# Two transformer blocks on one core: in the second block's attention, the older head's transposes and their copies go to the front of the round

### What does this kernel compute?

```python
def softmax_with_sink(logits, sink):
    full = jnp.concatenate([logits, jnp.broadcast_to(sink, logits.shape[:-1] + (1,))], axis=-1)
...
        s_ctx = jnp.einsum('bqgrd,bkgd->bgrqk', qb, kc).astype(F32) * scale
        s_win = jnp.einsum('bqgrd,bkgd->bgrqk', qb, kb).astype(F32) * scale
        s_win = jnp.where(valid, s_win, -jnp.inf)
        p = softmax_with_sink(jnp.concatenate([s_ctx, s_win], axis=-1), sink).astype(v.dtype)
        return (jnp.einsum('bgrqk,bkgd->bqgrd', p[..., :C], vc)
                + jnp.einsum('bgrqk,bkgd->bqgrd', p[..., C:], vb))
...
    sc = jnp.einsum('bqgrd,bkgd->bgrqk', qc, kc).astype(F32) * scale
    pc = softmax_with_sink(sc, sink).astype(vc.dtype)
    oc = jnp.einsum('bgrqk,bkgd->bqgrd', pc, vc).reshape(b, C, Q_DIM)
```

### What does the change do?

In TensorE's stream and in ScalarE's stream the part that belongs to head i-2 (transposes on TensorE, their copies on ScalarE) moves from the end of the round to its beginning. The round then is: transposes of head i-2, scores of head i, product with the values of head i-4. No instruction is added or taken away, and VectorE's stream is as it was.

```diff
--- before.py
+++ after.py
@@ -1095,12 +1095,12 @@
                 done(ins)
 
             for i in range(NHQ + 4):
+                if 2 <= i < NHQ + 2:
+                    turn_p2(i - 2)
                 if i < NHQ:
                     logits2(i)
                 if i >= 4:
                     attend2(i - 4)
-                if 2 <= i < NHQ + 2:
-                    turn_p2(i - 2)
             emptied(pe, ("o2", NHQ - 1))
             wide(io["w_o"], lambda k, t: OA[:, k, t * P:(t + 1) * P], KT, lambda h, t: ("wo2", 0, h, t), nt=4)
             feed_forward_sevens(0)
@@ -1521,6 +1521,13 @@
                 ins.then_inc(S("bank_read_by_act"), 1)
 
             for i in range(NHQ + 4):
+                if 2 <= i < NHQ + 2:
+                    h = i - 2
+                    for j in range(2):
+                        if j == 0 and h >= 3:
+                            peek(act, ("o2", h - 3))
+                        copy(("px", h, j), PXTS[h % 3][:, 2 * j:2 * j + 2, :].rearrange("p a b -> p (a b)"))
+                    copy(("pc", h), PCTS[h % 3].rearrange("p a b -> p (a b)"))
                 if i < NHQ:
                     exps2(i)
                 if i >= 4:
@@ -1530,13 +1537,6 @@
                     for q in range(NT):
                         ins = act.activation(o[:, :, q, :], b[64 * q:64 * q + 64, 0:T].rearrange("p (a n) -> p a n", a=2), ACT.Copy)
                     ins.then_inc(S("bank_read_by_act"), 1)
-                if 2 <= i < NHQ + 2:
-                    h = i - 2
-                    for j in range(2):
-                        if j == 0 and h >= 3:
-                            peek(act, ("o2", h - 3))
-                        copy(("px", h, j), PXTS[h % 3][:, 2 * j:2 * j + 2, :].rearrange("p a b -> p (a b)"))
-                    copy(("pc", h), PCTS[h % 3].rearrange("p a b -> p (a b)"))
             feed_forward_sevens(0)
 
             squares2(2, 4)
```

### What does the profiler show before the change?

How to read it: one execution, slowest core, us unless ns; L and a number is a source line. 1 busy time by engine, 2 the same in 40 slices (tenths; PEclk the granted TensorE clock), 3 DMA queues, 4 the chain that set the end, 5 groups by cost and what they waited for, 6 DMA issues and landing times. The chain is left out here.

```text
span 2689.3 us, 38412 instructions
## 1 busy us (share of the span) xinstructions
PE 2590.9 (96%) x16028; PEld 1976.1 (73%) x16028; DVE 1443.7 (54%) x2867; ACT 531.4 (20%) x1242; POOL 288.9 (11%) x312
## 2 busy tenths in 40 slices
PE   8999999999999999999989999999998999999998
PEld 6889886864688888687448656888886556666983
DVE  1574443986347443485444834555433378863741
ACT  1342110100035221110011742000002243421000
POOL 2002111210100111031000000000000135410000
PEclk9999999999999999999989999999999999999999
DMA  7331104886533211378752011222222433434542
GB/s 255 114 121 49 49 33 157 266 281 237 185 118 123 68 34 48 127 254 262 256 179 79 17 32 63 85 88 87 86 83 63 130 123 125 133 102 133 173 149 102
DMA packets 277124, 340.76 MB, mean 127 GB/s; under 512 B 7220, under 2 KB 227508, under 8 KB 276824
## 3 DMA queue, kind: packets, MB, share of 16 engines
q1 hardware_dynamic: 265168, 310.66, 35.2%
q10 hardware_dynamic: 8904, 17.67, 2.0%
q0 software_dynamic: 2880, 9.96, 1.1%
HBM read 337.08 MB, written 1.19 MB: 126 GB/s over the span
## 5 line engine op out<-in xcount | busy, mean ns | idle before, releaser
L959 PE MATMUL PS<-MEM 128*128 128x256 f32 (+1 forms) x2632 | 447.4, 332 | 0.0
L959 PEld LDWEIGHTS PS<-MEM 128*128 128x128 f32 x2632 | 406.6, 190 | 40.4 <-issue 0.5
L425 PE MATMUL PS<-MEM 128*128 128x512 f32 x944 | 408.2, 593 | 9.0 <-POOL MEM L2592 2.8
L386 PE MATMUL PS<-MEM 128*128 128x256 f32 x1632 | 358.9, 380 | 8.9 <-DMA MEM<-w_up 8.9
L1226 ACT ACTIVATE MEM<-PS 128x256 f32<-128x256 f32 (+4 forms) x403 | 167.1, 428 | 967.8 <-PE PS L386 233.0
L425 PEld LDWEIGHTS PS<-MEM 128*128 128x128 f32 x944 | 178.5, 190 | 234.0 <-issue 220.9
L386 PEld LDWEIGHTS PS<-MEM 128*128 128x128 f32 x1632 | 307.7, 190 | 55.3 <-DMA MEM<-w_up 13.3
L1741 DVE SCALAR_TENSOR_TENSOR MEM<-MEM 128x256 f32<-128x256 f32 x560 | 272.7, 520 | 12.0
L618 PE MATMUL PS<-MEM 128*128 128x256 f32 x768 | 172.3, 382 | 0.0
L2542 POOL TENSOR_TENSOR MEM<-MEM 128x1 f32<-128x1 f32 (+2 forms) x23 | 15.7, 681 | 1452.2 <-DVE MEM L2131 963.0
L1125 PE MATMUL PS<-MEM 128*128 128x512 f32 (+1 forms) x512 | 170.4, 485 | 0.0
(11 more groups left out here) (347 smaller groups left out, 3115.8 us busy)
## 6 DMA issues: line engine op xcount, KB each, us to landing
MEM<-w_in SPq DMA_DIRECT2D x54, 1024.0 KB, 5.3
MEM<-ada_w SPq DMA_DIRECT2D x48, 1024.0 KB, 5.3
MEM<-w_up SPq DMA_DIRECT2D x32, 1024.0 KB, 7.4
MEM<-w_down SPq DMA_DIRECT2D x32, 1024.0 KB, 5.1
MEM<-ssm_w_in SPq DMA_DIRECT2D x24, 1024.0 KB, 5.4
MEM<-ffn_gate SPq DMA_DIRECT2D x22, 1024.0 KB, 5.1
MEM<-ffn_up SPq DMA_DIRECT2D x22, 1024.0 KB, 5.1
MEM<-ffn_down SPq DMA_DIRECT2D x20, 1024.0 KB, 5.0
```

The source lines that it names most:

```text
L386: ins = pe.matmul(bank[:, 0:T], W[:, k, c * P:(c + 1) * P], XT[:, k, :], start=k == 0, stop=k == KT - 1)
L425: ins = pe.matmul(banks[t], src(kk, t), W[:, k, :], start=kk == 0, stop=kk == nk - 1)
L959: ins = pe.matmul(out, left[:, k, :], right[:, k, :], start=k == 0, stop=k == 3)
```

### What were the times without the change?

| what | value |
|---|---|
| median of 3 runs | 2691.91 us (2689.66 to 2692.25) |
| the profiled execution's own time | 2691.15 us |
| its span in the profile | 2689.3 us |
| TensorE matmul busy (PE) | 2590.9 us, 96% |
| TensorE weight load busy (PEld) | 1976.1 us, 73% |
| VectorE busy (DVE) | 1443.7 us, 54% |
| ScalarE busy (ACT) | 531.4 us, 20% |
| GpSimd busy (POOL) | 288.9 us, 11% |
| mean granted TensorE clock | 0.985 of full speed |

### What did the forecast say?

The prediction took a 7.2 us loop between TensorE and VectorE as the bound: 13 periods, 93.9 us against 59.1 us, +34.8 us, about 2 us for low clock, about 1 us back: +36 us, 2728 us, between 2718 and 2744 us.

### Faster or slower?

The edit cost 1.4% of the run time.

The changed kernel takes 2732.78 us (median of four runs, 2730.27 to 2733.57) against 2692.07 us: 1.0145 times as long, 95% interval 1.0124 to 1.0165. The span of the profiled execution is 2731.3 us, 42.0 us more. Nearly all of it arises in the attention of the second block: the projection behind it (L425) starts at 1616.32 us where it started at 1575.29 us, 41.0 us later, while the first scores (L1063) start at 1486.21 us in both.

A forecast was written before the change was run, and what follows sets the result against it.

The forecast's parts named there:

- a loop over two engines: Second block's attention: transposes, next scores, their maxima, scaling of the head before, next transposes form one round of 7.2 us.
- Always early: In the kernel before, the next head's scores go out before the transposes wait, so VectorE always has them early.
- the engines were already full: Before the change, TensorE is busy all of 5 us and ScalarE 4.88 us; no engine's own work exceeds 4.93 us.
- The period, forecast as 7.2 us: From one head's scores to the next: 1.46 + 1.16 + 4.54 + 0.06 us, together 7.2 us against 4.93 us.
- the 0.06 us of handing over: Estimated time for handing over between engines in each round, the one term not read from the profile.
- the prediction's sum: 13 x 7.2 = 93.9 us against 59.1 us, +34.8 us; first period about 2 us longer, tail about 1 us back.
- forecast of 13 periods in place of 12: The scores starting at 1499.86 us become head 2's instead of head 3's, so 13 periods follow up to head 15.
- The low clock: At the start of the periods the clock is 0.50 of full, making the first period about 2 us longer.
- A low clock in every period: Idle third of each period pulls the clock low again and again: period nears 9 us, ending at about 2750 us.
- The tail: The stretch behind the last head's scores was to give back about 1 us.
- The strongest way to the other side: Head i-2's scaled probabilities are ready when the round begins: about 2690 us; chances: faster 0.02, the same 0.03.

### Why was the prediction right, and which term was too small?

**The main cause.** The change made the kernel 40.7 us slower, by closing a loop over two engines. TensorE's transposes of a head wait for VectorE's scaling; VectorE's stream takes the maxima of the next head first and scales behind them; and these maxima need that head's scores from TensorE. With the scores issued ahead of the waiting transposes, VectorE had the next head at hand almost at once: in the whole stage its mask waited 4.0 us for TensorE's scores, 0.7 us at most, where it waits 45.9 us in the changed kernel. ("Always early", as the prediction had it, is too strong by these 4.0 us.) With the transposes first, nothing of the next head is issued until the scaling is done. The period became the sum 1.46 us (transposes) + 1.16 us (scores, up to the mask) + 4.54 us (VectorE's whole round) + 0.06 us = 7.22 us, where it was 4.93 us. That it is the order of scores and transposes, and not the place of the transposes ahead of the product with the values, was shown by putting back only the scores on TensorE with their exponentials on ScalarE: 2689.26 us, with the transposes still ahead of the product. That VectorE's work is in the loop was shown by cutting its scaling down to one column, 0.82 us less in each round: the period fell by 0.84 us and the changed kernel to 2719.23 us, while the same cut in the kernel before left 2691.03 us, no measurable change.

**That the engines were already full was not the limit that mattered.** The prediction said that TensorE and ScalarE were busy nearly all the time in rounds of 4.93 us, and that the length of a loop, not the work of an engine, would set the time. It was so: in a period of 7.22 us in the changed kernel TensorE waits 2.3 us, VectorE 2.7 us and ScalarE 2.4 us.

**The period, forecast as 7.2 us, was 7.22 us** in six of the 13 periods, and 7.30 to 7.52 us in three more. It could be read from the profile before, since its long terms were distances between instructions there: transposes to scores, scores to mask, mask to end of scaling. Only the 0.06 us of handing over was an estimate, and it was met. (The 93.9 us in the prediction's sum is 13 times the unrounded 7.22 us; 13 x 7.2 would be 93.6 us.) The forecast of 13 periods in place of 12 also held, because the transposes of head 0 start at 1497.11 us in both kernels, and what follows them is the scores of head 2 instead of head 3. These two together gave +34.8 us of the 41.0 us by which the stage got longer.

**The low clock was taken too small.** The prediction charged 2 us, one slow period after the start. The first period was 9.06 us, near that, but the next ones took 9.46 and 8.17 us, and one in the middle of the stage 8.17 us. In all, low clock cost the periods 6.2 us, and a stop of VectorE's 0.3 us more. After the waits of 3.77 and 3.58 us in the first two periods the clock was low each time (0.50 from 1506 to 1510 us and from 1516 to 1524 us). In later periods TensorE waited 2.3 us; the granted clock was 1.00 from 1528 to 1562 us and then 0.54 from 1564 to 1566 us. With matmuls of no use added into all of these waits but the last two the clock was held at 1.00, the 13 periods took 94.1 us instead of 100.35 us, and the changed kernel 2723.98 us. A low clock in every period, which the prediction had named as the way to about 2750 us, did not come. The Trainium skill ("TensorE: Matmul & The Clock Gate", section "What's actually happening") says that the array's clock has two states, 1.2 and 2.4 GHz, set by how busy TensorE has been lately, and its section "HAM oscillation — how this bites in real kernels" that a loop with waits can pay for the slow state again and again. The trace agrees, with granted clocks of 0.50 and 1.00, but only for some of the periods.

**The tail, the stretch behind the last head's scores, gave back 0.2 us, not 1 us.** The clock was low there too: 0.50 from 1600 to 1606 us. With the clock held up by the added matmuls the tail was 15.2 us long instead of 16.1 us (16.3 us before), which is the 1 us. So low clock explains both small misses, 4.2 us in the periods and about 0.8 us in the tail, together the 5 us between the forecast of +36 us and the +41 us measured; the 0.3 us stop is nearly offset by the forecast's sum of 35.8 us having been rounded up to 36 us.

**The strongest way to the other side,** that VectorE would have the scaled probabilities ready in time, so that the order would not matter and the time would be about 2690 us, did not come true: VectorE needs 4.54 us from the mask of one head to the end of the scaling of the head before, and can start that only when the scores are there, 2.6 us after the start of the transposes ahead of them.

**What was not isolated by a run of its own** is ScalarE's new order (copies ahead of exponentials). The trace leaves it little room: the exponentials start right behind VectorE's maxima, after 2.4 us without work, and ScalarE is nowhere on the chain that ended last from 1497 to 1608 us.

### What carries over to other kernels?

In a software pipeline over several engines, follow one signal round before moving a block in one engine's stream: add up the distances from the wait, through what is issued behind it, through the other engine's in-order work, back to the same wait. If that sum (7.2 us here) is above the present period (4.9 us), expect the move to cost the difference in every round, even if the engines are full; work that the other engine needs next has to be issued ahead of a wait for that engine. What the loop's idle time does to the clock comes on top (6.2 us here), and is the uncertain part of such a forecast.

### What did the runs show that had not been expected?

- Adding about 2 us of useless matmuls to most waits, and 7.1 us to the first, made the stage shorter: 13 periods took 94.1 us instead of 100.35 us.
- Waits that look the same had different effects on the clock. Four periods in a row with waits of 2.3 us ran at the upper level, and the clock then fell within the next one, at about 1562 us. With waits of 1.47 us, in the changed kernel with its scaling cut, it did not fall again after the first periods. What decides it was not worked out.
- VectorE's scaling of one column in place of 512 or 256 is far from free here: four such instructions take 0.59 us, against 1.41 us for the full ones.
- With the order scores, transposes, product with the values, rounds take 4.83 to 4.85 us from 1517 us on, where those of the kernel before alternate between about 4.8 and 5.1 us: 12 periods take 1560.74 - 1502.64 = 58.1 us against 59.1 us. The longer rounds before are those in which the two score products (L1063) take 1.34 us instead of 1.16 us; what delays them there is open.
